# A two-layer decoder step on 8 cores: order of the attention steps, and second-layer weights in pieces

## The chip, the cores and the metric

The kernel runs on all 8 cores of one Trainium2 chip. Each core takes one sequence of the prompt (2048 tokens) and 16 of the 128 decode samples; the cores don't exchange data. The metric is the device time of the slowest core in microseconds, as the median of several runs.

## The reference

Two layers with a residual stream `x` of width 1024, and a final RMSNorm. Cut to what matters:

```python
def even_layer(h, ...):          # layer 0, h = rmsnorm(x)
    q, k, v, g, a_low, hb, gate_b, gate_c, z_b = split(h @ w_in)
    log_a = log_sigmoid(a_low @ w_gate_up + b_gate_up) / 16
    # chunks: b = cumsum(log_a); qe = q*exp(b); ke = k*exp(-b)
    # scores = tril(qe @ ke.T); o = scores @ v + qe @ S; S = exp(b_last) * (S + ke.T @ v)
    o = rmsnorm(o, gla_norm_g) * silu(g)
    y = gate_b * dwconv3(gate_c * hb) * silu(z_b)
    return concat([o, y]) @ w_out
def odd_layer(h, ...):           # layer 1, h = rmsnorm(x + out)
    a, a_gate, z = split(h @ w_in + b_in)
    y = causal_dwconv31(a * sigmoid(a_gate))
    y = silu(layernorm(y + b_dw)) * silu(z)
    return y @ w_out + b_out
```

The same is done for the decode samples, one token each, with given states; all new states are outputs.

## The kernel before

Every engine has a program of its own, written out by hand; semaphores alone tie them together, and each engine and each DMA queue works strictly in the order of its program. There are three stages.

Stage one (about 265 us) normalizes and transposes the input into `hT` and computes the short-conv half `yT` (L696).

Stage two is the attention: 16 steps, one for each chunk of 128 tokens, in the loops `for t in range(16)` of `pe_P2`, `act_P2` and `dve_P2`. In step t TensorE handles chunk t's scores and output and, between them, chunk t+1's projections. The parts that the change touches are these. `pe_low(t)` makes the 16-wide gate code of a chunk (L717), VectorE copies it to `aaug` (`dve_low`, L1522), and `pe_la` multiplies it up to 512 gates (L727). ScalarE's `act_front1` makes the softplus of them with Exp (L1166) and Ln (L1169), and `pe_b` its cumulative sum (L733, L736). `pe_sc(t)` makes the scores (L773), `dve_sc` masks them into `scm` (L1540), and `pe_o` multiplies them with v (L787). `pe_h1(t-2)` transposes the normed residual of two chunks ago (L856) for the second layer; that norm's sum of squares and its rstd are `act_x1` (L1245 to L1249), and `act_onorm` (L1202 to L1209) is the same for the attention output. `dve_om` writes the gated output `om` (L1564), which `pe_omT` transposes (L812). The output product has two halves, `out0` and `out1`, each with 8 matmuls on `yT` (L823) and 8 on the attention output (L831). Steps 0 to 7 also update the samples' recurrent state: GpSimd loads and stores it, ScalarE casts it (`act_cast`, L1236), TensorE multiplies (`pe_state`, L880 and L891).

Of the eight PSUM banks five are handed out in rotation, in the order of the list built with `r5(...)`; the rotation is thus part of each engine's order.

Stage three is the second layer, eight blocks of 128 channels. In block c TensorE makes the two gated projections (`pe_cproj`, L983) and then the 31-tap conv of block c-1 (`pe_conv`, L998) with the statistics (L1010). The conv input is stored to the DRAM buffer `ud` (L474) by SyncE and read back in another layout into `X` (L479, tile `sb_cc`). GpSimd makes the conv's weight tiles `Wcv`, 64 products with a ring of eight buffers (L640), and issues the loads of the remaining weights `Wz` and `Woc` from its queue; those loads convert fp32 to bf16. After the blocks come the z projection (L1030) and the output product (L1054).

Of the kernel before, what the change touches and what calls it, by code (L numbers as in the profile page):

```python
# [56 lines left out]
def build_nc():  # L57
# [218 lines left out]
    for key in (("a", 16), ("la", 16), ("a", 0), ("la", 0), ("q", 16), ("k", 16), ("b", 0), ("bl", 0), ("q", 0), ("k", 0),  # L276
                ("v", 16), ("pt", 16), ("pt2", 16), ("tqk", 0), ("v0", 0), ("v1", 0), ("us", 0), ("us", 1), ("up", 0)):
        r5(key)
    for t in range(16):
        nx = t < 15  # L280
        if nx:
            r5(("a", t + 1))
        r5(("sc", t))
# [41 lines left out]
        r5(("out1", t))  # L325
    for st in range(9):
# [136 lines left out]
    def sp_C():  # L463
# [7 lines left out]
        for c in range(9):  # L471
            if c < 8:
# [17 lines left out]
                for q in range(max(0, 2 * c - 7), min(8, 2 * c - 5)):  # L490
# [142 lines left out]
    def pool_C():  # L633
# [3 lines left out]
        for g in range(64):  # L637
# [5 lines left out]
            if g == 31:  # L643
                pool.wait_ge(*is_full(("g0", 15)))
                pool.wait_ge(*is_full(("g1", 15)))
                for c in range(8):
                    pool.dma_start(out=Wz[:, c], in_=D["w_z"][c]).then_inc(S("wz_in"), 16)
            if g == 47:
                for n in range(2):
                    pool.wait_ge(*is_full(("out%d" % n, 15)))  # L650
                pool.dma_start(out=Woc, in_=D["w_oc"]).then_inc(S("woc_in"), 16)
# [246 lines left out]
    def pe_P2():  # L898
# [27 lines left out]
        pe.transpose(bk(("up", 0))[:16, 0:128], ust[:].rearrange("p j c -> p (j c)"), identf[:]).then_inc(*fills(("up", 0)))  # L926
        for t in range(16):
            nx = t < 15
            if nx:
                pe_low(t + 1)  # L930
            pe_sc(t)
# [36 lines left out]
            pe_out_o(t, 0)  # L968
            pe_out_o(t, 1)
# [87 lines left out]
    def pe_cout_b(b):  # L1057
        pe.wait_ge(S("pool_ycT"), 8 * b + 8)
        if b == 0:
            pe.wait_ge(S("woc_in"), 16)  # L1060
# [201 lines left out]
    def act_P2():  # L1262
# [21 lines left out]
        for t in range(16):  # L1284
            nx = t < 15
            if t > 0:
                act_x1(t - 1)
# [4 lines left out]
            if nx:  # L1292
                act_front1(t + 1)
                act_v(t + 1, 0)
                act_front2(t + 1)
            act_onorm(t)
            if t == 9:
                act_onorm_s()
            if t < 8:
                act_cast(4 * t + 2)  # L1300
                act_cast(4 * t + 3)
# [57 lines left out]
    def act_C():  # L1359
# [270 lines left out]
    def dve_P2():  # L1630
# [26 lines left out]
        dve_tqk(0)  # L1657
        for t in range(16):
            nx = t < 15
            if nx:  # L1660
                dve_low(t + 1)
            dve_sc(t)
# [41 lines left out]
            dve_out(t, 0)  # L1704
# [323 lines left out]
```

## Time and profile before

| | us |
|---|---|
| median of 3 runs | 979.86 (979.64 to 981.11) |
| the profiled execution, its own time | 981.23 |
| its span on core 0, the slowest | 980.1 |
| busy on core 0: TensorE | 886.8 (90%) |
| VectorE, ScalarE, GpSimd | 534.1, 459.5, 231.7 |
| TensorE's part of the chain that ended last | 67% |

The span runs from the first to the last instruction of a core; the time holds the little that lies around it. Busy times overlap. In rows of a timeline the first number is the start in us from the span's start, the second the length; "xN" is a number of instructions, and brackets hold the idle time before and what ended it. PE is TensorE, ACT ScalarE, DVE VectorE, POOL GpSimd, SPq SyncE's queue.

### The profile page before, as it was taken

Reading aid. Unit: us, or ns where it says so; the run is one execution under the profiler, and the core shown is the slowest. Engines: PE = TensorE matmul, PEld = TensorE weight load, DVE = VectorE, ACT = ScalarE, POOL = GpSimd, SP = SyncE. Lnnn points to the kernel's source line nnn. Section 1 sums busy time; section 2 is a strip of 40 time slices with the busy share of each in tenths; the row PEclk is TensorE's granted clock in tenths of the full one; section 3 lists DMA queues with packets and bytes.
Section 4 is the critical chain, followed back from the end, with each engine's and each line's share of the span. In section 5 each row is a group of like instructions: output and inputs, shape, how many; then the busy total and the mean of one; then the engine's idle time right before and its main releaser. Section 6 shows DMA issues by size and latency. Waiting matters only on the chain.

```text
span 980.1 us, 17802 instructions; the slowest of 8 cores (963.5 to 980.1 us)
## 1 busy us (share of the span) xinstructions
PE 886.8 (90%) x5635; PEld 479.4 (49%) x5695; DVE 534.1 (54%) x980; ACT 459.5 (47%) x941; POOL 231.7 (24%) x230
## 2 busy tenths in 40 slices
PE   1899999999789899999999999989999969998995
PEld 1555555555444444444444444445555636554542
DVE  3677656565536455555544444444344533447887
ACT  4554222222246456556555555542333413665673
POOL 2000100000111222222101111223545736725440
PEclk9999999999989999999999999999999989999998
DMA  8991399500044433333301111195365884554385
GB/s 232 237 178 27 41 174 169 91 1 1 26 107 137 140 130 130 130 129 130 108 22 44 43 45 44 44 181 153 110 214 141 204 203 159 154 136 141 88 309 218
DMA packets 64727, 121.73 MB, mean 124 GB/s; under 512 B 6767, under 2 KB 41087, under 8 KB 63453
## 3 DMA queue, kind: packets, MB, share of 16 engines
q1 hardware_dynamic: 51357, 75.76, 24.3%
q0 software_dynamic: 13280, 44.83, 22.6%
q8 instruction: 49, 0.80, 0.3%
q14 instruction: 41, 0.34, 0.1%
HBM read 109.42 MB, written 40.57 MB: 153 GB/s over the span
## 4 chain that ended last, share of the span: by engine, by line
PE 67%; ACT 11%; DMA 8%; issue 6%; DVE 5%; SPq 2%; POOL 1%; ACTq 0%; DVEq 0%; POOLq 0%; another core or an unknown queue 0%
PE ps L696 19%; PE ps L755 12%; PE ps L983 8%; PE ps L1030 5%; PE ps L823 5%; PE ps L831 5%; PE ps L1054 4%; DMA glas<-sb_s0r 2%; PE ps L998 2%; DMA sb_cc<-ud 2%; DMA sb_rr<-x 2%; DMA ud<-sb_cc 2%; ACT sb_rr L1134 1%; ACT L1247 1%; ACT sb_xn L1245 1%
## 5 line engine op out<-in xcount | busy, mean ns | idle before, releaser
L696 PE MATMUL ps<-sb_hT,sb_Wsc 128*128 128x416 bf16 (+1 forms) x1280 | 226.2, 340 | 1.2 <-DVE sb_hT L1454 1.2
L755 PE MATMUL ps<-sb_rr,sb_hT 128*128 128x512 bf16 x747 | 174.5, 385 | 1.3 <-issue 0.3
L696 PEld LDWEIGHTS ps<-sb_hT,sb_Wsc 128*128 128x128 bf16 x1280 | 125.7, 98 | 100.4 <-issue 4.1
L755 PEld LDWEIGHTS ps<-sb_rr,sb_hT 128*128 128x128 bf16 x768 | 75.1, 99 | 86.5 <-issue 7.4
L983 PE MATMUL ps<-sb_hT,sb_rr 128*128 128x416 bf16 (+1 forms) x640 | 113.0, 338 | 0.7 <-DVE sb_cc L1722 0.7
L640 POOL TENSOR_TENSOR sb_cc<-sb_cc 128x640 bf16<-128x640 f32 x64 | 79.3, 1275 | 67.7 <-PE ps L998 67.6
L983 PEld LDWEIGHTS ps<-sb_hT,sb_rr 128*128 128x128 bf16 x640 | 62.0, 98 | 49.4 <-issue 0.8
L569 POOL DMA_DIRECT2D sb_s0r<-sgla x32 | 22.6, 708 | 236.1 <-DVE sb_yT L1493 140.8
L1245 ACT ACTIVATE sb_xn<-sb_xt 128x1024 bf16<-128x1024 f32 x16 | 16.9, 1056 | 118.8 <-PE ps L856 100.7
L1722 DVE SCALAR_TENSOR_TENSOR sb_cc<-ps,sb_smalls,sb_cc 128x416 bf16<-128x416 f32 (+1 forms) x40 | 37.8, 948 | 51.6 <-ACT sb_cc L1367 51.5
L823 PE MATMUL ps<-sb_Wob,sb_yT 128*128 128x512 bf16 x252 | 61.9, 387 | 0.2
L1367 ACT ACTIVATE sb_cc<-ps,sb_smalls 128x416 f32<-128x416 f32 (+1 forms) x40 | 24.2, 604 | 78.5 <-PE ps L983 78.5
L831 PE MATMUL ps<-sb_rr,sb_omTf 128*128 128x512 bf16 x245 | 57.3, 380 | 0.6
L1586 DVE TENSOR_TENSOR sb_xt<-ps,sb_xt 128x512 f32<-128x512 f32 x32 | 22.1, 692 | 62.5 <-PE ps L831 62.5
L1030 PE MATMUL ps<-sb_hT,sb_rr 128*128 128x512 bf16 x249 | 55.5, 379 | 0.6 <-issue 0.3
L1148 ACT ACTIVATE sb_szb<-ps 128x416 f32<-128x416 f32 (+1 forms) x40 | 20.6, 514 | 74.5 <-PE ps L696 74.5
L1479 DVE SCALAR_TENSOR_TENSOR sb_tb<-sb_ub,sb_smalls,sb_tb 128x416 f32<-128x416 f32 (+1 forms) x40 | 25.8, 645 | 48.9 <-ACT sb_tb L1150 48.9
L998 PE MATMUL ps<-sb_cc 128*128 128x256 bf16 x320 | 42.3, 283 | 8.6 <-DMA sb_cc<-ud 8.6
L626 POOL TENSOR_TENSOR sb_xt<-sb_xt,sb_s0r 128x512 f32<-128x512 f32 x14 | 17.5, 1265 | 135.4 <-DVE sb_xn L1595 135.4
L1146 ACT COPY sb_rr<-ps 128x416 f32<-128x416 f32 (+1 forms) x40 | 20.0, 500 | 60.4 <-PE ps L696 57.4
L1054 PE MATMUL ps<-sb_rr,sb_cc 128*128 128x512 bf16 x187 | 43.0, 390 | 3.4 <-POOL sb_cc L669 2.7
L1556 DVE SCALAR_TENSOR_TENSOR sb_Ut<-sb_Ut,sb_dec,ps 128x256 f32<-128x256 f32 x60 | 26.0, 477 | 31.9 <-PE ps L798 31.7
(258 smaller groups left out, 1371.6 us busy)
## 6 DMA issues: line engine op xcount, KB each, us to landing
sb_rr<-x SPq DMA_DIRECT2D x16, 512.0 KB, 17.6
sb_xt<-x SPq DMA_DIRECT2D x16, 512.0 KB, 3.7
sb_s0r<-sgla POOLq DMA_DIRECT2D x32, 256.0 KB, 3.0
glas<-sb_s0r POOLq DMA_DIRECT2D x32, 256.0 KB, 3.0
x1d<-sb_xt SPq DMA_DIRECT2D x16, 512.0 KB, 2.6
yd<-sb_cc SPq DMA_DIRECT2D x64, 128.0 KB, 4.1
sb_cc<-yd SPq DMA_DIRECT2D x32, 256.0 KB, 4.2
sb_Wsc<-w_sc POOLq DMA_DIRECT2D x7, 1024.0 KB, 30.5
```

The source lines that it names most:

```text
L640: pool.tensor_tensor(out=Wcv[g % 8].rearrange("k m (p c) -> k (m p) c", p=8), in0=eye16.rearrange("k (o c) -> k o c", o=1).broadcast_to([1 ...
L696: mm = pe.matmul(bk(key)[:, :n], Wsc[c % 5][:, g, kc, :], hT[:, kc, 416 * b:416 * b + n], start=(kc == 0), stop=(kc == 7))
L755: mm = pe.matmul(bk((nm, t))[:nt(t), :], hT[:, kc, col0(t):col0(t) + nt(t)], WG[nm][:, kc, :], start=(kc == 0), stop=(kc == 7))
L823: pe.matmul(bk(key)[:], yT[:, c, col0(t):col0(t) + 128], Wob[:, c, n * 512:(n + 1) * 512], start=(c == 0), stop=False)
L831: mm = pe.matmul(bk(key)[:], omTf[:, kc * 128:(kc + 1) * 128], Wot[:, kc, n * 512:(n + 1) * 512], start=False, stop=(kc == 7))
L983: mm = pe.matmul(bk(key)[:, :n], Wab[c][:, kc, g, :], hT[:, kc, 416 * b:416 * b + n], start=(kc == 0), stop=(kc == 7))
L998: mm = pe.matmul(bk(key)[:, 256 * i:256 * (i + 1)], Wcv[g % 8][:, m, :], X[c % 2][:, g % 8, 4 - m:260 - m], start=(m == 0), stop=(m == 4))
L1030: mm = pe.matmul(bk(key)[:], Wz[:, c, kc, :], hT[:, kc, 1024 * h + 512 * j:1024 * h + 512 * (j + 1)], start=(kc == 0), stop=(kc == 7))
L1054: mm = pe.matmul(bk(key)[:], ycT[b][:, c, 128 * p:128 * (p + 1)], Woc[:, c, n * 512:(n + 1) * 512], start=(c == 0), stop=(c == 7))
L1245: act.activation(out=xn1[:], in_=xt[t % 2][:], func=AF.Square, accum_out=ssq1[:, t:t + 1]).then_inc(S("act_ssq1"), 1)
L1556: ins = dve.scalar_tensor_tensor(out=Ut[:, h, :], in0=Ut[:, h, :], scalar=dec[(t - 1) % 3][:, h:h + 1], in1=pd, op0=ALU.mult, op1=ALU.add)
L1722: dve.scalar_tensor_tensor(out=uc[c % 2][:, :, 52 * b:52 * b + np_ // 8], in0=pa[:, :np_].rearrange("k (n p) -> k p n", p=8), scalar=bias, ...
```

## The change

1. In each attention step the gate code of chunk t+2 and the scores of chunk t+1 move from the start of the next step to between the last two output halves, on TensorE, on VectorE and in the rotation of banks.
2. ScalarE computes the softplus of chunk t+1 ahead of the residual norm of chunk t-1, and the casts of the state's second pair ahead of the output's sum of squares.
3. GpSimd issues the loads of Wz one by one between the products 16 to 23 (before: all eight after product 31), and Woc in eight pieces, one after every fourth product from 27 to 55 (before: one load after product 47).
4. SyncE reads the residual rows 2, 4 and 6 one block later; the samples' last rstd moves ahead of two others on ScalarE.

```diff
@@ the rotation of banks @@
         r5(("out0", t))
         r5(("omT", t))
         r5(("out1", t))
+        if t < 14:
+            r5(("a", t + 2))
+        if nx:
+            r5(("sc", t + 1))
@@ sp_C @@
-                for q in range(max(0, 2 * c - 7), min(8, 2 * c - 5)):
+                for q in ((0,), (1,), (2, 3), (4, 5), (6, 7))[c - 3] if c >= 3 else ():
@@ pool_C @@
-            if g == 31:
+            if g == 15:
                 pool.wait_ge(*is_full(("g0", 15)))
                 pool.wait_ge(*is_full(("g1", 15)))
-                for c in range(8):
-                    pool.dma_start(out=Wz[:, c], in_=D["w_z"][c]).then_inc(S("wz_in"), 16)
-            if g == 47:
                 for n in range(2):
                     pool.wait_ge(*is_full(("out%d" % n, 15)))
-                pool.dma_start(out=Woc, in_=D["w_oc"]).then_inc(S("woc_in"), 16)
+            if 16 <= g < 24:
+                pool.dma_start(out=Wz[:, g - 16], in_=D["w_z"][g - 16]).then_inc(S("wz_in"), 16)
+            if 24 <= g < 56 and g % 4 == 3:
+                pool.dma_start(out=Woc[:, g // 4 - 6], in_=D["w_oc"][:, g // 4 - 6]).then_inc(S("woc_in"), 16)
@@ pe_P2 (dve_P2 likewise) @@
+        pe_low(1)
+        pe_sc(0)
         for t in range(16):
             nx = t < 15
-            if nx:
-                pe_low(t + 1)
-            pe_sc(t)
...
             pe_out_y(t, 1)
             pe_out_o(t, 0)
+            if t < 14:
+                pe_low(t + 2)
+            if nx:
+                pe_sc(t + 1)
             pe_out_o(t, 1)
@@ act_P2 @@
+            if nx:
+                act_front1(t + 1)
             if t > 0:
                 act_x1(t - 1)
...
             if nx:
-                act_front1(t + 1)
                 act_v(t + 1, 0)
                 act_front2(t + 1)
+            if t < 8:
+                act_cast(4 * t + 2)
+                act_cast(4 * t + 3)
             act_onorm(t)
             if t == 9:
                 act_onorm_s()
-            if t < 8:
-                act_cast(4 * t + 2)
-                act_cast(4 * t + 3)
@@ act_C @@
         for i in range(4):
             act_sq(8 + i)
             act_fin(2 + i, 8 + i, 9 + i)
-        act.wait_ge(*is_full(("xq", 1)))
-        act.activation(out=rstd2[:, 16:17], ...)   # Ln, then Exp
+            if i == 1:
+                act.wait_ge(*is_full(("xq", 1)))
+                act.activation(out=rstd2[:, 16:17], ...)   # Ln, then Exp
```

TensorE, the end of attention step 1 and the start of step 2, before:

```order
L831 MATMUL ps<-sb_rr,sb_omTf 128x512 x16
L717 MATMUL ps<-sb_hT,sb_Wga 32x128 x8
L773 MATMUL ps<-sb_qkT 128x128 x4
L856 MATMUL ps<-sb_identb,sb_xn 128x128 x8
L727 MATMUL ps<-sb_wgu,sb_aaug 128x512
```

The same place after the change; line numbers are those of the changed kernel, one higher here:

```order
L832 MATMUL ps<-sb_rr,sb_omTf 128x512 x8
L718 MATMUL ps<-sb_hT,sb_Wga 32x128 x8
L774 MATMUL ps<-sb_qkT 128x128 x4
L832 MATMUL ps<-sb_rr,sb_omTf 128x512 x8
L857 MATMUL ps<-sb_identb,sb_xn 128x128 x8
L728 MATMUL ps<-sb_wgu,sb_aaug 128x512
```

Gate code and scores now stand inside the output product; eight matmuls and the transposes lie between the gate code and its up-projection.

ScalarE in the same step, before: the residual norm's Square, Ln and Exp, the softplus, the copy of v, the three exponentials of the cumulative gate, the output's squares with Ln and Exp, and the casts:

```order
L1245 ACTIVATE sb_xn,sb_ssq<-sb_xt 128x1024
L1247 ACTIVATE sb_rstd<-sb_ssq,sb_eps_r 128x1
L1249 ACTIVATE sb_rstd<-sb_rstd 128x1
L1166 ACTIVATE ps<-ps 128x512
L1169 ACTIVATE sb_la<-ps,sb_one_t 128x512
L1183 CAST sb_vbf<-ps 128x512
L1175 ACTIVATE sb_rr<-ps 128x512
L1176 ACTIVATE sb_rr<-ps 128x512
L1178 ACTIVATE sb_dec<-ps 128x4
L1202 ACTIVATE sb_om,sb_ossq<-ps 128x256 x4
L1207 ACTIVATE sb_rso<-sb_ossq,sb_eps_r 128x4
L1209 ACTIVATE sb_rso<-sb_rso 128x4
```

and after:

```order
L1170 ACTIVATE ps<-ps 128x512
L1173 ACTIVATE sb_la<-ps,sb_one_t 128x512
L1249 ACTIVATE sb_xn,sb_ssq<-sb_xt 128x1024
L1251 ACTIVATE sb_rstd<-sb_ssq,sb_eps_r 128x1
L1253 ACTIVATE sb_rstd<-sb_rstd 128x1
L1187 CAST sb_vbf<-ps 128x512
L1179 ACTIVATE sb_rr<-ps 128x512
L1180 ACTIVATE sb_rr<-ps 128x512
L1182 ACTIVATE sb_dec<-ps 128x4
L1240 CAST sb_snr<-sb_s0r 128x512 x2
L1206 ACTIVATE sb_om,sb_ossq<-ps 128x256 x4
L1211 ACTIVATE sb_rso<-sb_ossq,sb_eps_r 128x4
```

The softplus (Exp, Ln) has passed the norm, and the pair of casts has passed the squares.

GpSimd in the second layer, before, from the first weight tile on:

```order
L640 TENSOR_TENSOR sb_cc<-sb_cc 128x640 x32
L647 DMA sb_rr<-w_z 128x1024 x8
L640 TENSOR_TENSOR sb_cc<-sb_cc 128x640 x8
L631 TENSOR_TENSOR sb_rr<-sb_rr 128x1024
L640 TENSOR_TENSOR sb_cc<-sb_cc 128x640 x8
L651 DMA sb_rr<-w_oc 128x8192
```

and after, the first tiles and two of the loads of Wz:

```order
L641 TENSOR_TENSOR sb_cc<-sb_cc 128x640 x17
L650 DMA sb_rr<-w_z 128x1024
L641 TENSOR_TENSOR sb_cc<-sb_cc 128x640
L650 DMA sb_rr<-w_z 128x1024
```

The loads of Wz start after 17 weight tiles instead of 32, with a tile between any two.

## Rows read from the trace of the kernel before

**Rows 1.** The cores: span, mean granted clock

```profile
core 0: 980.1 us, clock 0.977
core 1: 964.1 us, clock 0.987
...
core 7: 975.3 us, clock 0.982
```

**Rows 2.** TensorE's waits on core 0: total us, times, longest

```profile
PE ps L998 <- DMA sb_cc<-ud: 8.6, 1, 8.6
PE ps L891 <- ACT sb_snr L1236: 8.0, 8, 3.2
```

**Rows 3.** Timeline of step 8: start us, length us, engine, line [idle before]

```profile
485.19 0.61 PE L856 MATMUL ps<-sb_identb,sb_xn 128*128 128x128 bf16 x8
...
486.11 0.38 PE L727 MATMUL ps<-sb_wgu,sb_aaug 128*128 128x512 bf16 x1 [0.31 <-DVE sb_aaug L1522]
...
487.02 0.27 PE L787 MATMUL ps<-sb_vbf,sb_scm 128*128 128x256 bf16 x1 [0.54 <-DVE sb_scm L1540]
...
488.11 1.89 PE L755 MATMUL ps<-sb_rr,sb_hT 128*128 128x512 bf16 x8
...
488.91 0.58 ACT L1166 ACTIVATE ps<-ps 128x512 f32<-128x512 f32 x1
...
490.52 0.38 PE L733 MATMUL ps<-sb_la,sb_trib 128*128 128x512 bf16 x1 [0.52 <-ACT sb_la L1169]
...
498.10 1.74 DVE L1564 SCALAR_TENSOR_TENSOR sb_om<-ps,sb_rso,sb_sghr 128x256 bf16<-128x256 f32 x4 [0.84 <-ACT sb_sghr L1225]
...
501.86 0.61 PE L812 MATMUL ps<-sb_identb,sb_om 128*128 128x128 bf16 x8
```

**Rows 4.** Timeline of step 5, core 0

```profile
412.30 0.61 PE L856 MATMUL ps<-sb_identb,sb_xn 128*128 128x128 bf16 x8
...
413.54 0.38 PE L727 MATMUL ps<-sb_wgu,sb_aaug 128*128 128x512 bf16 x1 [0.63 <-DVE sb_aaug L1522]
...
422.73 0.40 PE L891 MATMUL ps<-sb_snr,sb_qaM 128*32 128x256 bf16 x4 [0.63 <-ACT sb_snr L1236]
```

**Rows 5.** Timeline where the sample rows' gate is computed, core 0

```profile
269.01 0.30 PE L725 MATMUL ps<-sb_wgu,sb_aaug 128*32 128x128 bf16 x4 [3.50 <-DVE sb_aaug L1522]
...
269.40 1.28 ACT L1166 ACT_TABLE_LOAD   x1 [6.70 <-PE ps L725]
...
270.70 0.26 ACT L1166 ACTIVATE ps<-ps 128x128 f32<-128x128 f32 x1
```

**Rows 6.** Timeline of TensorE on core 0, second layer

```profile
737.44 1.26 PE L998 MATMUL ps<-sb_cc 128*128 128x256 bf16 x10
...
777.55 1.26 PE L998 MATMUL ps<-sb_cc 128*128 128x256 bf16 x10
...
783.46 14.13 PE L983 MATMUL ps<-sb_hT,sb_rr 128*128 128x416 bf16 x80
806.15 2.29 PE L998 MATMUL ps<-sb_cc 128*128 128x256 bf16 x10 [8.56 <-DMA sb_cc<-ud]
...
814.25 14.13 PE L983 MATMUL ps<-sb_hT,sb_rr 128*128 128x416 bf16 x80
```

**Rows 7.** Timeline of SyncE's queue on core 0

```profile
759.97 0.34 SPq L474 DMA_DIRECT2D ud<-sb_cc  x1
771.00 3.62 SPq L479 DMA_DIRECT2D sb_cc<-ud  x8
```

**Rows 8.** Timeline of GpSimd on core 0

```profile
718.97 9.89 POOL L640 TENSOR_TENSOR sb_cc<-sb_cc 128x640 bf16<-128x640 f32 x8 [9.92 <-PE ps L998]
...
748.68 4.31 POOL L647 DMA_DIRECT2D sb_rr<-w_z  x8
...
788.78 0.60 POOL L651 DMA_DIRECT2D sb_rr<-w_oc  x1
```

**Rows 9.** Timeline of TensorE on core 7

```profile
779.03 2.29 PE L998 MATMUL ps<-sb_cc 128*128 128x256 bf16 x10 [3.48 <-DMA sb_cc<-ud]
```

More of the change, by code:

```diff
@@ L276, in build_nc @@
     for key in (("a", 16), ("la", 16), ("a", 0), ("la", 0), ("q", 16), ("k", 16), ("b", 0), ("bl", 0), ("q", 0), ("k", 0),
-                ("v", 16), ("pt", 16), ("pt2", 16), ("tqk", 0), ("v0", 0), ("v1", 0), ("us", 0), ("us", 1), ("up", 0)):
+                ("v", 16), ("pt", 16), ("pt2", 16), ("tqk", 0), ("v0", 0), ("v1", 0), ("us", 0), ("us", 1), ("up", 0), ("a", 1), ("sc", 0)):
         r5(key)
@@ L280, in build_nc @@
         nx = t < 15
-        if nx:
-            r5(("a", t + 1))
-        r5(("sc", t))
         if t >= 2:
@@ L926, in pe_P2 @@
         pe.transpose(bk(("up", 0))[:16, 0:128], ust[:].rearrange("p j c -> p (j c)"), identf[:]).then_inc(*fills(("up", 0)))
+        pe_low(1)
+        pe_sc(0)
         for t in range(16):
             nx = t < 15
-            if nx:
-                pe_low(t + 1)
-            pe_sc(t)
             if t >= 2:
@@ L1059, in pe_cout_b @@
         if b == 0:
-            pe.wait_ge(S("woc_in"), 16)
+            pe.wait_ge(S("woc_in"), 16 * 8)
         for p in range(4):
@@ L1423, in act_C @@
             act_fin(2 + i, 8 + i, 9 + i)
-        act.wait_ge(*is_full(("xq", 1)))
-        act.activation(out=rstd2[:, 16:17], in_=bk(("xq", 1))[:, 0:1], func=AF.Ln, scale=1.0 / 1024, bias=eps_r[:, 0:1]).then_inc(*reads_out(("xq", 1)))
-        act.wait_ge(*is_read(("xq", 1)))
-        act.activation(out=rstd2[:, 16:17], in_=rstd2[:, 16:17], func=AF.Exp, scale=-0.5).then_inc(S("act_r2s"), 1)
+            if i == 1:
+                act.wait_ge(*is_full(("xq", 1)))
+                act.activation(out=rstd2[:, 16:17], in_=bk(("xq", 1))[:, 0:1], func=AF.Ln, scale=1.0 / 1024, bias=eps_r[:, 0:1]).then_inc(*reads_out(("xq", 1)))
+                act.wait_ge(*is_read(("xq", 1)))
+                act.activation(out=rstd2[:, 16:17], in_=rstd2[:, 16:17], func=AF.Exp, scale=-0.5).then_inc(S("act_r2s"), 1)
         for i in range(3):
@@ L1657, in dve_P2 @@
         dve_tqk(0)
+        dve_low(1)
+        dve_sc(0)
         for t in range(16):
             nx = t < 15
-            if nx:
-                dve_low(t + 1)
-            dve_sc(t)
             if t >= 2:
@@ L1704, in dve_P2 @@
             dve_out(t, 0)
+            if t < 14:
+                dve_low(t + 2)
+            if nx:
+                dve_sc(t + 1)
             dve_out(t, 1)
```

## The prediction

> **What bounds the kernel now.** I read the cores first: core 0 sets the time with 980.1 us, core 1 needs 964.1 and core 7 975.3 [rows 1]. The profile's table of busy time gives TensorE 886.8 us, over 90% of core 0's span, and no other engine over 55%, so TensorE is the bound, and what can be won is what it loses to waits and to a lower clock. The chain that ended last agrees: two thirds of it is TensorE. So the question for each edit is which TensorE wait it removes. The list of waits names the two largest that this diff touches: 8.6 us, in one piece, for the second layer's conv input to come back from DRAM, and 8.0 us in eight pieces for the cast of the sample state [rows 2]. The others are small and return in each attention step, so I read them from the timeline of one step without the state work (step 8) and one with it (step 5) [rows 3, 4].
>
> **Spacing.** Durations in the timeline overlap, so a loss is taken from start to start. A run of 80 matmuls of 416 columns takes 14.13 us [rows 6]: 0.177 us each, hence about 0.217 for 512 columns and 0.054 for 128. These are estimates from that row.
>
> **Steps 8 to 14, before.** H is the start of the transposes of the normed residual, 485.19 [rows 3]. The gate's up-projection (L727) starts at 486.11, where 8 x 0.054 allows H + 0.43: 0.49 us lost to the copy of the gate code. The output matmuls (L787) start 0.91 after it instead of 0.217: 0.69 lost to masked scores. The cumulative gate (L733) starts 2.41 after the v projection at 488.11, which needs 8 x 0.217 = 1.74: 0.67 lost to softplus on ScalarE, which stands there behind the residual's norm. Sum 1.85.
>
> **The same steps, after.** Gate code and scores are issued between the last two output halves. VectorE's small copies then lie beside eight matmuls (1.7 us), which is their cover, so the first two losses go. Softplus is first on ScalarE, so it inherits the load of the activation table. What that costs is in the trace: the matmul before it starts at 269.01, the load at 269.40, after the wait and not ahead of it, and Exp at 270.70 [rows 5]. So Exp starts 1.69 after the up-projection (1.77 with the longer matmul here), and the cumulative gate follows Exp by 490.52 - 488.91 = 1.61 [rows 3]. It is ready at H + 0.43 + 1.77 + 1.61 = H + 3.81. TensorE gets there at H + 0.43 + 0.22 + 1.09 (L787 to v) + 1.74 = H + 3.48. It still waits 0.33. Net 1.85 - 0.33 = 1.52 per step, seven steps: **10.6 us**. Bounds: 0.5 a step if new waits fill most of it, 1.85 if the load hides.
>
> What is late next: ScalarE does the same work in another order and starts at nearly the same place after H, so the gated output stays ready at 498.10 + 1.74 = H + 14.65. TensorE transposes it at 501.86, H + 16.67, and after the change at H + 15.15. 0.5 us of cover is left of 2.0. I cost this at nothing; each 0.1 of error past it is 0.7 us in all.
>
> **Steps 2 to 7.** The up-projection loses 413.54 - 412.30 - 0.43 = 0.81, and the second pair of state matmuls 0.63 to the cast (L1236) [rows 4]. The cast now stands ahead of the output's sum of squares; by the same sums it ends about as TensorE arrives, so 0.63 goes too. Softplus has more cover there, since the state matmuls stand between. 1.44 each, six steps: **8.6 us**. Bounds 0.8 and 1.7.
>
> **Steps 0, 1 and 15: nothing.** The longest of the eight cast waits is 3.2 us [rows 2]; on the timeline it is step 1's, and its cast waits for a load behind GpSimd's state stores. An earlier TensorE only waits longer there. In step 15 no projections of a next step hide ScalarE's chain, and moving the scores gains nothing. Bounds: from a loss of 1 us (the last half ends a little later relative to the chain) to a gain of 2.4.
>
> **Second layer's weights.** Before, GpSimd issues eight loads of Wz at 748.68 in a burst and Woc as one load at 788.78 [rows 8]. Around the first, the store of block 4's conv input goes out at 759.97 and its read-back only at 771.00: 11 us for a store [rows 7]. Around the second, the read-back of block 5 is late and TensorE idles 8.56; the four conv groups after it take 814.25 - 806.15 = 8.10 against 783.46 - 777.55 = 5.91 in an undisturbed block [rows 6], its first group at 2.29 us against 1.26: the engine is at its lower clock after the wait. Together 8.56 + 2.19 = **10.7 us**. After the change Woc comes in eight pieces of 256 KB, one per four tap products, two in a block of about 20 us. TensorE first needs them in the layer's last product, after all conv blocks. Wz moves two blocks ahead, one piece per product: eight products and eight issues take 9.89 + 4.31 = 14.2 us from 718.97 [rows 8], and end at 733.2, ahead of the conv groups at 737.44 that use the last products [rows 6]. Block 2's store is issued as the first piece is, so no backlog lies in front of it. That is why I take zero for a new wait. Bounds: zero, and 10.7 again, if the transfers meet there as they did around 800. Moving reads of the residual by a block and the sample rows' rstd between two finals on ScalarE I cost at nothing: the tail's VectorE uses neither sooner than before, TensorE and the last rows cover them; lost cover would cost about 1.3 us.
>
> The Trainium skill, DMA: Bandwidth & Descriptors (Rules for kernel authors; Anatomy of one DMA) speaks against pieces: it asks for 1 MiB or more per transfer and gives about 2 us fixed for each. By it seven more pieces of Woc would cost some 14 us of transfer latency, an estimate. No one waits for them here, so it would be zero on the path; no run shows the pieces yet.
>
> **Sum.** 10.6 + 8.6 + 10.7 = 29.9 us. The profiled execution took 981.23, so 951.3. That execution was 1.4 us above the median of 979.86; I leave that inside the range and say **951**. Other cores don't hold it up: core 7 loses 3.48 to the same wait [rows 9] and with the attention part ends near 975.3 - 3.5 - 19.2 = 952.6, less its own cold matmuls (2.29 against 1.26 for a group).
>
> **Rivals.**
> *1. The transfers meet elsewhere.* Wz's pieces, with the scores of stores and read-backs of blocks 2 and 3, bring a wait back. For it: core 7 waited 3.48 us behind the Wz burst [rows 9], and 4 MB of fp32 stay 4 MB. Against: it is paced, and has no backlog ahead of the store. Price 3.5 to 10.7, about 7: **958**. Chance 0.20.
> *2. ScalarE's chain becomes the bound of the steps.* If a switch of tables holds softplus by another 1.38 us, steps 8 to 14 lose all of that (9.7) and steps 2 to 7 about 0.9 each (5.2): 951.3 + 14.9 = **966**. For it: only 0.33 and 0.5 us separate the sums. Against: Exp starts 1.30 after the load does [rows 5], so no such hold is seen. Chance 0.10. The Trainium skill, ScalarE: Activation LUTs (What ACT_TABLE_LOAD costs), counts a drain of about 1.38 us on top of the 1.28 of the load. By that rule it would be 966, by the row 951; the trace agrees with the load's 1.28 and shows no drain before the function.
> *3. The edits do less than their waits.* The small waits come back under other names (state loads behind GpSimd, gated output): attention gives half, 9.6, weights all: 981.2 - 9.6 - 10.7 = **961**. For it: four of the new margins are under 1 us. Chance 0.12.
> *4. Slower.* Issues of Wz between tap products hold GpSimd, and the conv groups wait for taps. It has 737.44 - 733.2 = 4.2 us in hand. To eat the whole gain and 2 us more, each of eight issues must cost (29.9 + 2 + 4.2) / 8 + 0.54 = 5.1 us; the burst shows 0.54 each [rows 8]. At 5.5 us each it is **985**. Chance 0.03.
>
> **Numbers.** My forecast holds 0.55, with its own range 947 to 956 (the bounds of steps 0 and 1 and of the margins). The range 945 to 964 takes in rivals 1 and 3 and leaves out 2 and 4 (0.13) and little else. 0.2% is 2 us, about what measurement can tell here: forecast and rivals 1 to 3 are all faster (0.97), less 0.02 for several of them at once, which could end at no change; slower is rival 4: faster 0.95, same 0.02, slower 0.03.
>
> **What would show it.** In the profile after: no wait before the gate's up-projection or the output matmuls in steps 2 to 14; under 0.5 us before the cumulative gate; a step 8 about 1.5 us shorter; no wait of L998's kind over 1 us on any core, and store to read-back of block 4 under 5 us. I am wrong if the table load or a drain shows as over 1 us before the cumulative gate, if the transposes of the gated output begin to wait, or if blocks 2 and 3 show the DMA wait that blocks 5 and 6 lose.

## The result, and the profile after

The changed kernel takes 973.65 us (median; 970.44 in the profiled execution, its fastest), the kernel before in the same comparison 980.49: ratio 0.9928, 95% interval 0.9911 to 0.9945. It is faster by 7 us; the prediction said 951 us with a range of 945 to 964. In the profiled pair it is 981.23 against 970.44, so 10.8 us where the sum had 29.9. (The ratios and their intervals leave out executions in which one die was slowed down; the medians take them in, which puts them up to 0.7 us higher, and 2.9 in the run with the attention part alone.) ("Tap" below is VectorE's sample tap product, L1747 before and L1756 after.)

Lines after the change lie a few higher: L717 is L718, L727 is L728, L787 is L788, L755 is L756, L812 is L813, L880 is L881, L891 is L892, L983 is L987, L998 is L1002. The cores of the changed kernel, to be held against [rows 1]:

```profile
core 0: 969.4 us, clock 0.978
core 1: 963.6 us, clock 0.982
...
core 7: 963.2 us, clock 0.981
```

Before, core 0 stood alone at 980.1 with core 1 at 964.1; core 0 has won 10.7 us and core 1 only 0.5. The list of TensorE's waits on core 0, to be held against [rows 2] (line, releaser: us in total, times, longest):

```profile
PE ps L756 <- ACT sb_sghr L1229: 6.8, 8, 1.9
PE ps L987 <- DVE sb_cc L1731: 5.9, 3, 2.6
PE ps L813 <- DVE sb_om L1570: 5.4, 1, 5.4
...
PE ps L881 <- DVE sb_xt L1592: 3.1, 7, 0.7
...
PE ps L892 <- ACT sb_snr L1240: 2.2, 2, 1.9
PE ps L1002 <- DMA sb_cc<-ud: 2.1, 1, 2.1
```

The two waits of [rows 2] have gone down (8.6 for the conv input to 2.1, 8.0 for the casts to 2.2), and three that were not in the prediction have come: the v1 projection waits for Silu, the state product for the residual's add, and a projection of the second layer for VectorE.

**Steps 8 to 14 went as worked out, most of them.** Step 8, answering [rows 3]:

```profile
480.59 0.61 PE L857 MATMUL ps<-sb_identb,sb_xn 128*128 128x128 bf16 x8
481.04 0.38 PE L728 MATMUL ps<-sb_wgu,sb_aaug 128*128 128x512 bf16 x1
481.25 0.27 PE L788 MATMUL ps<-sb_vbf,sb_scm 128*128 128x256 bf16 x1
...
481.50 1.28 ACT L1170 ACT_TABLE_LOAD   x1 [8.42 <-PE ps L728]
...
482.79 0.58 ACT L1170 ACTIVATE ps<-ps 128x512 f32<-128x512 f32 x1
...
484.40 0.38 PE L734 MATMUL ps<-sb_la,sb_trib 128*128 128x512 bf16 x1 [0.17 <-issue]
```

H is 480.59, and the cumulative gate starts at H + 3.81, the figure of the prediction; the up-projection and the output matmuls start at H + 0.45 and H + 0.66 with no wait. The start of the gate code (L717, L718) marks a step. Step 8 fell from 22.85 to 21.34 us. Steps 8 to 14 gained 1.51, 1.46, 0.86, 1.52, 1.69, 0.52 and 0.77: 8.3 us and not 10.6. In three of them a small extra piece of the sample rows takes a PSUM bank that VectorE's last add now reads later.

**Steps 2 to 7 gained 2.7 us and not 8.6.** TensorE in step 5, answering [rows 4]:

```profile
409.42 0.38 PE L728 MATMUL ps<-sb_wgu,sb_aaug 128*128 128x512 bf16 x1
410.19 0.39 PE L881 MATMUL ps<-sb_vS,sb_kms 32*128 32x256 bf16 x4 [0.39 <-DVE sb_xt L1592]
...
418.08 0.40 PE L892 MATMUL ps<-sb_snr,sb_qaM 128*32 128x256 bf16 x4
...
422.77 1.46 PE L756 MATMUL ps<-sb_rr,sb_hT 128*128 128x512 bf16 x6 [0.73 <-ACT sb_sghr L1229]
```

Both predicted waits are gone (up-projection, cast), and two stand at other places. Each is a wait for a PSUM bank, of five that the keys take in turn: v1's bank is that of gate half 0, which Silu must have read, and the state product's is that of the last output half, which the residual's add must have read. ScalarE shows why Silu is no earlier:

```profile
419.01 1.71 ACT L1198 ACTIVATE sb_Sbf<-sb_Ut,sb_dec 128x256 bf16<-128x256 f32 x4
420.73 1.28 ACT L1229 ACT_TABLE_LOAD   x1
422.03 1.08 ACT L1229 ACTIVATE sb_sghr<-ps 128x512 f32<-128x512 f32 x2
```

**The second layer gained nothing on core 0, and lost 5 to 7 us on five of the other seven.** From the first projection matmul of the layer to the first z matmul it takes 166.8 us on core 0 (165.8 before). The wait of 8.56 us and the slow conv groups behind it are gone. In their place there are two kinds of loss. One is the wait of 2.10 us for the conv input of block 2. The other is a wait of 2.6 us for VectorE, twice. TensorE at the first of the two:

```profile
766.41 7.33 PE L987 MATMUL ps<-sb_hT,sb_rr 128*128 128x416 bf16 x32 [2.60 <-DVE sb_cc L1731]
```

VectorE in the same stretch, with the tap that holds it:

```profile
760.00 4.64 DVE L1756 TENSOR_TENSOR sb_cc<-sb_cc 128x480 f32<-128x480 f32 x1
764.75 0.65 DVE L1759 TENSOR_REDUCE sb_cc<-sb_cc 128x16 f32<-128x480 f32 x1
765.32 0.95 DVE L1731 SCALAR_TENSOR_TENSOR sb_cc<-ps,sb_smalls,sb_cc 128x416 bf16<-128x416 f32 x1
766.18 0.66 DVE L1756 TENSOR_TENSOR sb_cc<-sb_cc 128x480 f32<-128x480 f32 x1
```

One instruction of one shape takes 0.66 us or 4.64. GpSimd meanwhile:

```profile
756.24 4.96 POOL L641 TENSOR_TENSOR sb_cc<-sb_cc 128x640 bf16<-128x640 f32 x4
761.15 0.59 POOL L652 DMA_DIRECT2D sb_rr<-w_oc  x1
761.76 2.35 POOL L632 TENSOR_TENSOR sb_rr<-sb_rr 128x1024 f32<-128x1024 f32 x1
```

The tap ends at 764.64, 0.53 behind the end of the bias add (764.11). It has waited for the end of the product and for all of the add. The kernel before has the same meeting, on VectorE and on GpSimd:

```profile
768.38 1.11 DVE L1747 TENSOR_TENSOR sb_cc<-sb_cc 128x480 f32<-128x480 f32 x1
```

```profile
762.78 6.19 POOL L640 TENSOR_TENSOR sb_cc<-sb_cc 128x640 bf16<-128x640 f32 x5
768.93 2.77 POOL L631 TENSOR_TENSOR sb_rr<-sb_rr 128x1024 f32<-128x1024 f32 x1
```

There the tap starts 0.59 us ahead of the last product's end, gets its turn between product and add, and the add takes 2.77 instead of 2.35. After the change it starts 1.20 ahead. All eight cores show both stretched taps, once in each of two blocks.

What such a wait costs beyond its 2.6 us depends on the clock behind it. On core 0 the clock falls behind both waits (0.57 in the four us behind the first), and the distance between two conv blocks grows from 19.88 to 24.3 and 24.1 us. On core 2 it falls behind the first (24.1 us) and not behind the second (22.6 us). These are core 2's 32 matmuls behind the two waits:

```profile
759.30 7.13 PE L987 MATMUL ps<-sb_hT,sb_rr 128*128 128x416 bf16 x32 [2.59 <-DVE sb_cc L1731]
783.38 5.68 PE L987 MATMUL ps<-sb_hT,sb_rr 128*128 128x416 bf16 x32 [2.59 <-DVE sb_cc L1731]
```

### The profile page after: what moved, and what is told of

It is laid out like the page before. It is cut to its first block, busy times and chain, and to the rows that moved or that the text cites. A ratio compares the mean times of both kernels' runs of the same rounds, so it can differ in the third digit from the quotient of the medians.

```text
span 969.4 us, 17809 instructions; the slowest of 8 cores (959.9 to 969.4 us)
## 1 busy us (share of the span) xinstructions
PE 886.0 (91%) x5635; PEld 477.9 (49%) x5695; DVE 539.9 (56%) x980; ACT 457.0 (47%) x941; POOL 235.6 (24%) x237
## 4 chain that ended last, share of the span: by engine, by line
PE 66%; ACT 13%; DVE 7%; issue 6%; DMA 6%; SPq 1%; POOL 1%; ACTq 0%; DVEq 0%; POOLq 0%
PE ps L697 19%; PE ps L756 10%; PE ps L987 9%; PE ps L1034 5%; PE ps L832 5%; PE ps L824 5%; PE ps L1058 4%; PE ps L1002 3%; DMA glas<-sb_s0r 2%; DMA sb_rr<-x 2%; ACT sb_om L1206 1%; DMA sb_cc<-ud 1%; ACT sb_rr L1138 1%; ACT sb_xn L1249 1%; ACT L1170 1%
## 5 line engine op out<-in xcount | busy, mean ns | idle before, releaser
L756 PE MATMUL ps<-sb_rr,sb_hT 128*128 128x512 bf16 x746 | 174.2, 383 | 8.3 <-ACT sb_sghr L1229 6.8
L987 PE MATMUL ps<-sb_hT,sb_rr 128*128 128x416 bf16 (+1 forms) x640 | 116.5, 344 | 5.9 <-DVE sb_cc L1731 5.9
L756 PEld LDWEIGHTS ps<-sb_rr,sb_hT 128*128 128x128 bf16 x768 | 74.1, 98 | 94.3 <-issue 16.6
L987 PEld LDWEIGHTS ps<-sb_hT,sb_rr 128*128 128x128 bf16 x640 | 62.7, 99 | 57.3 <-issue 10.5
L570 POOL DMA_DIRECT2D sb_s0r<-sgla x32 | 22.6, 709 | 236.4 <-DVE sb_yT L1499 140.8
L832 PE MATMUL ps<-sb_rr,sb_omTf 128*128 128x512 bf16 x245 | 60.0, 382 | 0.6
L670 POOL TENSOR_TENSOR sb_cc<-sb_cc 128x512 bf16<-128x512 f32 x24 | 32.8, 1368 | 44.7 <-ACT sb_cc L1339 43.4
L1002 PE MATMUL ps<-sb_cc 128*128 128x256 bf16 x320 | 41.5, 279 | 2.1 <-DMA sb_cc<-ud 2.1
```

Source lines behind the costliest of these rows:

```text
L670: pool.tensor_tensor(out=ycT[b][:, c, :], in0=sl[k % 2], in1=szc[u % 10][:, 512 * (b % 2):512 * (b % 2 + 1)], op=ALU.mult).then_inc(S("poo ...
L756: mm = pe.matmul(bk((nm, t))[:nt(t), :], hT[:, kc, col0(t):col0(t) + nt(t)], WG[nm][:, kc, :], start=(kc == 0), stop=(kc == 7))
L832: mm = pe.matmul(bk(key)[:], omTf[:, kc * 128:(kc + 1) * 128], Wot[:, kc, n * 512:(n + 1) * 512], start=False, stop=(kc == 7))
L987: mm = pe.matmul(bk(key)[:, :n], Wab[c][:, kc, g, :], hT[:, kc, 416 * b:416 * b + n], start=(kc == 0), stop=(kc == 7))
L1002: mm = pe.matmul(bk(key)[:, 256 * i:256 * (i + 1)], Wcv[g % 8][:, m, :], X[c % 2][:, g % 8, 4 - m:260 - m], start=(m == 0), stop=(m == 4))
```

## The experiments

The number given is the ratio to the kernel before, run on the same chip, with its 95% interval. Layer lengths are worked out from the timelines, from the first projection matmul of the second layer to the first z matmul.

**The two parts apart.** First the attention part alone.

```diff
-        if nx:
-            r5(("a", t + 1))
-        r5(("sc", t))
...
         r5(("out1", t))
+        if t < 14:
+            r5(("a", t + 2))
+        if nx:
+            r5(("sc", t + 1))
```

The calls of TensorE, ScalarE and VectorE move with it as in the change.

> The kernel before with the attention part of the change alone; the second layer's weights, the residual reads and the sample rows' rstd stay as before. Theory A (the attention part is worth what the two traces show from the first state step to the end of step 15 on core 0, 12.2 us, and the second layer then loses 8.56 us to its conv input again): 981.2 - 12.2 = 969, ratio 0.988. Rival B (attention gives the 19.2 us of the prediction, and only together with the moved weights is part of it lost): 962, ratio 0.981. In the trace A wants state steps of 23.9 us with 0.7 us before the v1 projection, B wants steps of 22.9.

Measured: 975.79 us, 0.9918 (0.9886 to 0.9950). State steps are 23.88 us, as theory A wants, and the second layer is reached at 655 to 660 us as in the changed kernel, but the burst of weights costs more than it did. This is core 5, the slowest:

```profile
802.28 2.29 PE L1002 MATMUL ps<-sb_cc 128*128 128x256 bf16 x10 [12.71 <-DMA sb_cc<-ud]
```

Five of the eight cores wait 7.3 to 12.7 us here, and only core 0 waited that long before ([rows 6], 8.56). So A's steps hold, and its assumption that the conv input waits as before was too small: its ratio was 0.988. Its 12.2 us was too much as well: from the gate code of step 0 to the second layer core 0 takes 382.4 us before and 371.5 after the change, so 10.9.

Then everything else of the change alone.

```diff
+            if 16 <= g < 24:
+                pool.dma_start(out=Wz[:, g - 16], in_=D["w_z"][g - 16]).then_inc(S("wz_in"), 16)
+            if 24 <= g < 56 and g % 4 == 3:
+                pool.dma_start(out=Woc[:, g // 4 - 6], in_=D["w_oc"][:, g // 4 - 6]).then_inc(S("woc_in"), 16)
```

> The kernel before with everything of the change but the attention part: Wz and Woc in pieces, residual reads by pairs later, rstd of the sample rows between two finals. Theory A (the wait of 8.56 us on core 0 goes, but VectorE's sample taps beside GpSimd's work stretch to 4.6 us twice and the conv input of block 2 comes late): second layer within 1 us of before on core 0, 981, and 5 to 8 us longer on cores that had no such wait before; ratio 0.998 to 1.003. Rival B (the stretched taps come only from where the attention part has moved the layer's start): the full 10.7 us of the prediction, 970, ratio 0.989.

Measured: 985.83 us, 1.0048 (1.0030 to 1.0066): slower than before. The two stretched taps are there (two waits of 2.6 us on every core), so they don't come from where the attention part puts the layer. All cores also wait for the conv input of block 2, 2.5 to 7.1 us, and the layer takes 165 to 172 us. Theory A had the mechanism and half the size (on core 0 the layer is 6.7 us longer than before, and A said 1).

**Why the taps stretch.**

```diff
-            if 24 <= g < 56 and g % 4 == 3:
-                pool.dma_start(out=Woc[:, g // 4 - 6], in_=D["w_oc"][:, g // 4 - 6]).then_inc(S("woc_in"), 16)
             if 39 <= g < 63 and g % 8 == 7:
                 pool_row(g // 8 - 4)
+            if 24 <= g < 56 and g % 4 == 3:
+                pool.dma_start(out=Woc[:, g // 4 - 6], in_=D["w_oc"][:, g // 4 - 6]).then_inc(S("woc_in"), 16)
```

> The changed kernel with one thing moved: after products 39 and 47 (and 55) GpSimd does the residual's bias add first and issues the piece of Woc behind it, so no DMA issue stands between a product and a bias add. Theory A (a sample tap on VectorE waits for GpSimd's running instruction, and gets its turn between two adjacent ones, as before in 1.1 us, but not when a DMA issue stands between): both taps of 4.64 us fall to 1.1, TensorE's two waits of 2.60 us go with the cold matmuls behind them, 6 to 8 us off: 963 in the profile, ratio to the kernel before 0.981 to 0.985. Rival B (any issue of a piece near the tap, on either side, or the load on memory of the piece stretches it): taps still over 3 us, time as the changed kernel's, 0.99.

Measured: 972.5 us, 0.9905 (0.9882 to 0.9928). My theory A fell: the taps still take 4.03 us. On core 2, a tap, and GpSimd:

```profile
766.75 4.03 DVE L1756 TENSOR_TENSOR sb_cc<-sb_cc 128x480 f32<-128x480 f32 x1
```

```profile
762.37 0.59 POOL L654 DMA_DIRECT2D sb_rr<-w_oc  x1
762.99 4.96 POOL L641 TENSOR_TENSOR sb_cc<-sb_cc 128x640 bf16<-128x640 f32 x4
767.92 2.34 POOL L632 TENSOR_TENSOR sb_rr<-sb_rr 128x1024 f32<-128x1024 f32 x1
```

No issue stands between product and add here, and yet the tap waits for both. What is left of the change is the issue in the middle of the run (762.37): it makes the run 0.61 us longer, and 0.59 + 0.61 is the 1.20 us by which the tap now starts ahead of the last product's end. The next run takes that issue away.

```diff
             if 39 <= g < 63 and g % 8 == 7:
                 pool_row(g // 8 - 4)
+            if 31 <= g < 56 and g % 8 == 7:
+                for c in (g // 4 - 7, g // 4 - 6):
+                    pool.dma_start(out=Woc[:, c], in_=D["w_oc"][:, c]).then_inc(S("woc_in"), 16)
```

> The changed kernel with the pieces of Woc moved: none is issued in the middle of GpSimd's run of eight products, two are issued behind the run and its bias add. Theory A (the piece in the middle makes the run 0.6 us longer, so VectorE's tap starts 1.20 us ahead of the end of the last product instead of 0.59, misses the gap between product and bias add and waits for both): taps back at 1.1 us, no wait of TensorE before a projection over 0.7 us in the layer, second layer 6.3 us shorter on cores without a DMA wait (162 to 156), ratio to the kernel before 0.985 to 0.987. Rival B (the tap is held wherever pieces and bias adds follow a run, wherever the piece stands): taps of 4 us stay, ratio 0.991.

Measured: 967.36 us, 0.9870 (0.9851 to 0.9890). On core 0, a tap, and GpSimd:

```profile
762.51 1.11 DVE L1757 TENSOR_TENSOR sb_cc<-sb_cc 128x480 f32<-128x480 f32 x1
```

```profile
753.21 9.90 POOL L641 TENSOR_TENSOR sb_cc<-sb_cc 128x640 bf16<-128x640 f32 x8 [8.68 <-PE ps L1003]
763.07 2.77 POOL L632 TENSOR_TENSOR sb_rr<-sb_rr 128x1024 f32<-128x1024 f32 x1
765.79 1.13 POOL L655 DMA_DIRECT2D sb_rr<-w_oc  x2
```

Product, tap and add stand as in the kernel before, to 0.05 us. The layer takes 154.7 us on the cores without a conv wait (161.6 to 161.8 in the changed kernel): one stretched tap cost 3.5 us on average, 2.8 where the clock holds and 4.2 where it falls.

```diff
-                if 3 <= c < 7 and b < 2:
-                    dve_taps_s(2 * c - 6 + b)
+                if 3 <= c < 7 and b in (2, 3):
+                    dve_taps_s(2 * c - 8 + b)
```

> The changed kernel with VectorE's two sample taps per block moved from the first two to the third and fourth token group, where GpSimd has nothing to do; GpSimd's order stays. Theory A (it is only the meeting with GpSimd's run that stretches the taps): all eight taps near 0.65 us, second layer 155 to 156 us on cores without a DMA wait, ratio 0.985 to 0.987. Rival B (the taps read rows that arrive late or VectorE is held by the pieces' traffic): the taps stay long at their new place, ratio 0.991.

Measured: 965.22 us, 0.9852 (0.9827 to 0.9877). GpSimd's order is the changed kernel's, no tap is over 0.8 us, and the only core without a conv wait has a layer of 154.7. Two different edits, one that shifts the meeting by 0.6 us and one that takes the taps out of it, end the loss.

**The conv input of block 2.** Its wait is 0 to 3.3 us in the changed kernel's trace by core, up to 7.1 with the pieces of Woc behind the runs.

```diff
+            if 15 <= g < 40 and g % 8 == 7:
+                for c in (g // 4 - 3, g // 4 - 2):
+                    pool.dma_start(out=Wz[:, c], in_=D["w_z"][c]).then_inc(S("wz_in"), 16)
+            if g in (47, 55, 63):
+                for c in range(3 * (g // 8 - 5), min(8, 3 * (g // 8 - 4))):
+                    pool.dma_start(out=Woc[:, c], in_=D["w_oc"][:, c]).then_inc(S("woc_in"), 16)
```

> As the run with the pieces of Woc behind GpSimd's runs, and the pieces of Wz too: two behind each of the runs that end with products 15, 23, 31 and 39, Woc in threes behind the next ones. Theory A (what waits remain for the conv input at block 2, 0 to 4 us by core, come from the eight pieces of Wz, one every 1.8 us, meeting block 2's store and read-back): no such wait over 1 us on any core, second layer near 155 us on all eight cores, ratio to the kernel before 0.981 to 0.984. Rival B (the waits are chance meetings of all loads of the chip and stay somewhere): as the run with Woc alone moved, waits of 1 to 4 us on some cores, 0.986.

Measured: 961.5 us, 0.9805 (0.9787 to 0.9823). The layer takes 154.7 to 155.5 us on all eight cores; the one wait over 0.5 us is 1.40 on core 4. So those waits did come from Wz's pieces, one every 1.8 us, and A holds but for that one. Here the weights do what the prediction wanted of them. Layer lengths in us, cores 0 to 7:

```
before                165.8 155.1 155.8 159.3 161.9 156.5 155.5 162.9
changed               166.8 162.3 161.6 164.8 162.0 161.6 162.3 161.8
attention only        166.9 156.0 162.0 165.6 170.4 169.9 164.1 168.2
weights only          172.5 169.2 171.8 168.3 172.2 168.6 169.8 165.2
Woc behind the runs   156.2 155.4 154.7 159.8 154.7 155.6 164.0 161.3
all behind the runs   154.9 154.7 154.7 154.7 155.5 154.7 154.9 154.7
```

**The banks.** Both bank edits together, then the first alone.

```diff
-            r5(("v1", t + 1))
-            r5(("tqk", t + 1))
+            for key in ("tqk", "v1") if t < 8 else ("v1", "tqk"):
+                r5((key, t + 1))
...
-        r5(("out1", t))
         if t < 14:
             r5(("a", t + 2))
         if nx:
             r5(("sc", t + 1))
+        r5(("out1", t))
```

> The changed kernel with another order of PSUM banks and nothing else: in steps 0 to 7 the v1 projection takes the bank of a state product instead of that of gate half 0 (the transposes of q and k take that one), and the last output half's bank is handed on one place later, behind gate code and scores. Theory A (the state steps lost the predicted gain to two bank waits, v1 behind Silu of gate half 0 at 0.73 us, state product behind the last output add at 0.3 to 0.4): state steps fall from 23.9 to about 22.8, steps 10, 13 and 14 by 0.3 each: 7 to 9 us off in all, 962 in the profile, ratio to the kernel before 0.98 to 0.984. Rival B (ScalarE's chain bounds the state step, whatever the bank): the wait moves on to the transposes of the gated output, under 3 us off, ratio 0.99.

> The changed kernel with one of the two bank edits alone: in steps 0 to 7 the v1 projection takes the bank of a state product and the transposes of q and k take that of gate half 0. Theory A (each of the two bank waits costs what it shows): 0.73 us per state step off, 5 to 6 us in all, and the 0.4 us wait of the state products for the last output add stays; ratio to the kernel before 0.986 to 0.987. Rival B (the two waits are in series, and without the other edit the state product's wait takes over): under 3 us off, 0.99 or more.

Measured: both 964.65 us, 0.9830 (0.9805 to 0.9855); the first alone 969.13, 0.9888 (0.9869 to 0.9907). State steps are 23.87 us in the changed kernel, 22.98 with v1's bank changed, 22.65 with both (24.31 before). TensorE in a state step with both:

```profile
426.95 0.38 PE L728 MATMUL ps<-sb_wgu,sb_aaug 128*128 128x512 bf16 x1
427.26 0.39 PE L881 MATMUL ps<-sb_vS,sb_kms 32*128 32x256 bf16 x4
...
435.28 0.40 PE L892 MATMUL ps<-sb_snr,sb_qaM 128*32 128x256 bf16 x4
435.61 5.35 PE L756 MATMUL ps<-sb_rr,sb_hT 128*128 128x512 bf16 x24
```

No wait is left. The waits are independent, 0.9 and 0.33 us a step. The first alone gives less in the median than its steps (0.9888, and 0.986 to 0.987 was expected): its second layer takes 161.7 to 169.4 us by core, with waits of up to 6.1 us for the conv input. Steps 2 to 7 gain 10.4 us against the kernel before, more than the 8.6 predicted. Of the sample rows' pieces only step 10's gets its 0.4 us; in step 13 the wait for the sample rows' rstd grows from 0.54 to 1.2 instead.

**All mended.** Both bank edits, all pieces behind the runs, taps late.

> The changed kernel with both bank edits, all pieces of weights behind GpSimd's runs, and the sample taps in the third and fourth token group. If the parts add up: attention ends as in the run with both bank edits, near 647 us on the slow cores, the second layer takes 154.7 us less about 2 us for the eight taps of 1.1 that become 0.65, and the end 145.7: 946 to 948, ratio to the kernel before 0.965 to 0.967. If they don't (an earlier second layer meets other transfers, as the run with both bank edits showed waits of 2 to 4 us where the changed kernel had 0 to 3): 950 to 953, 0.97.

Measured: 951.9 us, 0.9690 (0.9652 to 0.9728). The parts add up but for some 4 us in the median. In the profiled execution the cores end within 944.0 to 949.4, and the second layer takes 154.6 to 155.6 us with no wait over 1.1 us for the conv input, so other transfers are not what is left over; the slowest core reaches the layer at 649.3 us where 647 was assumed. It beats both kernels. That this is the predicted 951 bears nothing out: it takes two bank edits and a move of the taps that the change doesn't have.

**Single edits undone,** in the kernel with all mended.

```diff
-            if t < 8:
-                act_cast(4 * t + 2)
-                act_cast(4 * t + 3)
             act_onorm(t)
...
+            if t < 8:
+                act_cast(4 * t + 2)
+                act_cast(4 * t + 3)
```

> The run before with one thing undone: in steps 0 to 7 ScalarE's two casts of the sample state stand behind the output's sum of squares again. Theory A (the cast's time is fixed by ScalarE's chain, so TensorE, which now comes 1.0 us earlier, waits 0.63 + 1.0 = 1.7 us for it): state steps go back to about 24.3 us, all of their gain lost, 8 to 10 us more than the run before. Rival B (the moved casts are worth the 0.63 us per step that the kernel before showed, whatever stands around): state steps of 23.3, 4 us more.

Measured: 960.91 us, 0.9785 (0.9756 to 0.9815), 9 us more. State steps are 24.1 us, the cast wait is 1.38 us. A holds: an edit whose own wait was 0.63 us carries 1.45 of the 1.66 us that the step gained.

```diff
-            if nx:
-                act_front1(t + 1)
             if t > 0:
                 act_x1(t - 1)
...
             if nx:
+                act_front1(t + 1)
                 act_v(t + 1, 0)
```

> As the run with all mended, with one thing undone: ScalarE does the residual's norm ahead of softplus again, in all steps. Theory A (softplus then ends where it did before, the cumulative gate is ready at H + 5.33 us and not at H + 3.81, and TensorE is at H + 3.48): a wait of 1.85 us before the cumulative gate in steps 8 to 14, step 8 of 22.9 us instead of 21.3, all of their gain lost, and 1 to 1.5 us per state step: 15 to 20 us more than the run with all mended. Rival B (each edit is worth its own wait, here 0.67 - 0.33 = 0.34 us a step): 4 to 5 us more.

Measured: 976.03 us, 0.9942 (0.9918 to 0.9965), 24 us more, above A's range. Step 8 is 24.94 us on core 0, longer than the 22.85 before any change. TensorE:

```profile
478.15 0.61 PE L859 MATMUL ps<-sb_identb,sb_xn 128*128 128x128 bf16 x8
...
479.91 1.89 PE L758 MATMUL ps<-sb_rr,sb_hT 128*128 128x512 bf16 x8
483.89 0.38 PE L736 MATMUL ps<-sb_la,sb_trib 128*128 128x512 bf16 x1 [2.09 <-ACT sb_la L1175]
```

and the same engine by stretches (start to end, us; busy of TensorE, its weight loads, VectorE, ScalarE, GpSimd; then its granted clock, DMA share, GB/s):

```profile
480.00:484.00 4.00, 1.91 (x10) 0.71 (x9) 1.41 (x4) 3.73 (x8) 0.00 (x0) 1.00 0.33 131
484.00:488.00 4.00, 4.00 (x17) 1.72 (x17) 1.13 (x3) 3.46 (x15) 0.00 (x0) 0.61 0.00 0
```

Two terms were missing in A. The gate is ready at H + 5.74, not 5.33, since the last output half now ends later relative to H and the norm reads the residual behind it. And behind the wait of 2.09 us the granted clock is 0.61 of full speed for 4 us. What that costs shows on the other cores: all eight have the same wait of 2.09 us in step 8, and on cores 1, 4, 5 and 7 the step takes 23.25 us (on core 5 at a granted clock of 1.00 behind the wait), on cores 0, 2, 3 and 6 it takes 24.9. So of the 3.6 us against 21.33 the wait is 1.9 and the clock 1.7.

Last, an attempt at step 15.

```diff
             pe_out_y(t, 0)
+            if t == 15:
+                pe_out_y(t, 1)
             pe_omT(t)
-            pe_out_y(t, 1)
+            if t < 15:
+                pe_out_y(t, 1)
```

> As the run with all mended, and in step 15 alone TensorE does the second half of the conv branch's output product ahead of the transposes of the gated output, not behind them. Theory A (those transposes wait 5.2 us for VectorE whatever TensorE does, so eight matmuls of 1.7 us fit into the wait): wait 3.4 us, 1.7 to 2.5 us less in all, ratio 0.002 below the run with all mended. Rival B (the clock that falls in the wait falls anyway, or the matmuls run slower there): under 0.5 us.

Measured: 951.23 us, 0.9691 (0.9664 to 0.9717): no gain that shows. The interval alone doesn't rule out A's 1.7 us; the trace of core 0 does for that core, where the stretch from those matmuls to the second layer takes 15.1 us, and 14.8 without the edit. The wait falls from 5.37 to 3.43 us, but the copy that was hidden behind those matmuls is now waited for (0.94), and the granted clock is 0.50 and then 0.70 in the 8 us behind it, where without the edit it is 0.57 and then back at 1.00 after 4 us. B holds.

## Why the prediction was wrong

Two of its terms failed, the one of steps 2 to 7 and the one of the second layer's weights, and for one reason: each took away a wait and didn't ask what stands next on the path. Term by term on core 0, in its own order:

- **Steps 8 to 14: 10.6 predicted, 8.3 measured.** The mechanism was right to the hundredth in step 8 (1.51 for 1.52). The step that failed in small is "I cost this at nothing" for all that is late next: only the gated output was looked at. In steps 10, 13 and 14 the sample rows' pieces wait for a bank, 0.28 to 0.39 us each, and in step 13 0.54 for their rstd.
- **Steps 2 to 7: 8.6 predicted, 2.7 measured.** This step failed. The working took away 1.44 us of waits and never asked which buffer the matmuls behind them write to. "ScalarE does the same work in another order and starts at nearly the same place after H" is true, and is why it failed: Silu stays where it was after H (13.1 us, and 13.2 before, in step 5) while TensorE's v1 projection, which needs Silu's bank, comes 1.4 us sooner. With the banks changed the term is 10.4.
- **Steps 0, 1 and 15: nothing predicted;** 1.2 won in the first two, which is one sample: step 1 takes 24.9 to 31.1 us on core 0 from one kernel's trace to the next. Step 15 waits 5.4 instead of 3.5 us, and its last matmuls are slower (8.4 us against 7.3): 1.3 lost, just past the bound of 1.
- **Weights: 10.7 predicted, -1.0 measured.** This step failed too. The 8.56 and 2.19 did go. "GpSimd's issues between products" was costed for the conv groups that wait for products, and for nothing else; VectorE's taps, which meet the products and the bias add, were not looked at: 4.4 + 4.2 = 8.6 on core 0, where the clock falls behind both. And zero "for a new wait" was 3.2 us at block 2 by the distances of the conv blocks, 2.10 of it the wait and the rest slower matmuls. 10.8 - 8.6 - 3.2 = -1.0. The moved residual reads and the rstd, costed at nothing, were not run apart; from the first z matmul to the end core 0 takes 145.8 us before and 145.7 after.

Sum: 8.3 + 2.7 + 1.2 - 1.3 - 1.0 = 9.9, and core 0 reaches step 0 0.7 us sooner: 10.6 of the 10.7 by which its span fell. The median fell by 7, not 10.8: the profiled execution of the changed kernel was its fastest, and that of the kernel before lay above its median. The wait at block 2, 0 to 3.3 us by core, could make such a spread between executions; that it does is not shown, as the others have no trace.

The rivals. Number 3 ("come back under other names") describes the attention part, with the wrong names: banks, not state loads or gated output. Number 1 was right that the moved pieces would make the conv input of an early block late (block 2 alone), and small in the changed kernel, yet with the weights moved alone it adds 2.5 to 7.1 us on every core, and with the taps makes that kernel slower. Number 2 didn't happen: the load of the table takes 1.28 us in step 8 and Exp starts 1.29 after it, as in [rows 5]. By the drain that the Trainium skill adds (ScalarE: Activation LUTs, What ACT_TABLE_LOAD costs) the cumulative gate would start 1.38 later than it does; the trace disagrees, also where ScalarE is busy up to the load (in step 5 its work ends at 420.72, the load starts at 420.73 and Silu at 422.03). Number 4 had the right engine and the wrong victim.

Its tests, held against the trace: no wait before the up-projection, 0.3 us before the cumulative gate, step 8 shorter by 1.5 and the read-back of block 4 3.0 us behind its store (751.59, 754.61) all came true; no wait before the output matmuls nearly did (0.2 to 0.4 us in steps 10, 13 and 14); no conv wait over 1 us on any core did not (2.10 on core 0, 3.3 on core 3). None of them looked at the banks or the taps, where most of the loss was. The rule of 1 MiB or more per transfer (the Trainium skill, DMA: Bandwidth & Descriptors, Rules for kernel authors) was rightly held to be off the path as far as bytes go: a piece of Woc lands 6.1 us (median) after its issue and nobody waits for it. What a piece cost was its 0.6 us on GpSimd, in the middle of a run.

## What to carry to other kernels

When a wait is taken away, go through every instruction behind it on that engine and ask for the buffer it writes to: with banks handed out in turn, the next wait is the reader of the bank n places back. An instruction put into another engine's busy run costs its own length at the run's end, and the price is set by whoever meets that end. And undo each edit alone in the finished version: two edits whose own waits were 0.63 and 0.67 us a step turned out to be worth 9 and 24 us there, more together than the 22 us by which that version's attention is shorter, so such figures don't add up.

## What the runs showed of the hardware

- VectorE's fp32 product of two SBUF operands (128x480) takes 0.65 us alone and up to 4.64 beside GpSimd's products and add; the reduction behind it (one SBUF input) stays at 0.65. The Trainium skill, SBUF — State Buffer (Who interferes with whom), says that such a VectorE instruction and a GpSimd instruction that reads SBUF exclude each other, the later one waiting till the other is done. The trace agrees for taps that start 0.4 to 0.8 us ahead of a product's end (they end 0.5 behind it), but a tap that starts 1.20 ahead waits for the bias add behind it as well. Where a product follows and no add, a start 1.1 to 1.4 ahead gives a tap of only 1.7 to 1.9 us. And with the attention part alone two taps (2.93 us on core 2, 3.23 on core 6) have no product in front; they start 0.04 and 0.34 us before the add and still end 0.5 behind it. So which of the two starts first doesn't settle it. What does stays open: starts between 0.83 and 1.16 ahead of a product with an add behind were in no run.
- Behind a wait of 2 to 2.6 us the clock falls on some cores and not on others: with the norm first, in step 8, it is 1.00 before and 0.61 for the 4 us behind the wait on core 0 (2.4 GHz, and 1.2 for part of the stretch), and 1.00 throughout on core 5 behind the same 2.09 us. In the changed kernel core 2 shows both, behind two waits of 2.59 us. A fall costs 1.4 to 1.7 us. Where a wait is near 0.7 us, as in the changed kernel's state steps, the matmuls behind it keep their spacing.
- The burst of weights shows a wait of 8.6 us on one core before and of 7.3 to 12.7 on five cores once attention is some 10 us shorter. A wait for a transfer seen in one trace is a sample, not a size.
